# Two phases of a decoder step woven into one: input projections on two halves of the tokens, with the chunked recurrence running between them

## The chip, the cores and the metric

One core of a Trainium2 chip runs the kernel. The metric is the device time of one launch in microseconds, the median of the runs. Engines are named as in the profile: PE (matmuls, with PEld for its weight loads), DVE, ACT, POOL and SP, which here only issues DMAs. Each engine takes its instructions strictly in the order in which the program gives them to it, and waits on semaphores in that order.

## What is computed

One layer of a hybrid decoder, on 2048 prompt tokens and 64 sample tokens (8 sequences of 8), in float32.

```python
h = rmsnorm(x) * (1 + scale(c)) + shift(c)                 # 1024 features
qa, ka, va, za, qb, fb, ib, zb, ga, gb = split(h @ w_in)   # 72 tiles of 128 output columns
# branch A: dilated windowed attention, 3 groups x 8 heads, from qa, ka, va; times silu(za)
# branch B: recurrence, 4 heads, feature and value size 128:
f = lb + (1 - lb) * sigmoid(fb);  q = silu(qb)
S_t = diag(f_t) S_{t-1} + outer(1 - f_t, i_t);  o_t = S_t^T q_t
o_b = rmsnorm(o) * silu(zb)
y = x + gate * ((sigmoid(ga) * (A @ w_a) + sigmoid(gb) * (o_b @ w_b)) @ w_out)
```

Outputs are y, the new keys and values, and the final states of the recurrence.

## The kernel before

It runs five phases one after the other, each with its own buffers, and each ends only when its own stores have landed.

- `phase_input` normalises and modulates the tokens in six chunks of 352 columns and leaves h in SBUF for all 2112 tokens as a rounded part `h_high` and a remainder `h_low`. A product of two float32 numbers is made later from three products of such parts.
- `phase_project` multiplies h by 72 weight tiles. A job is one tile (two for the kinds `value` and `input`, whose output has tokens as rows). Jobs of the other kinds run over `CHUNKS` = 5 chunks of 448 or 384 columns; one chunk is a unit, `features(U)` (L490), of 8 x 3 = 24 matmuls into one of `BANKS` = 5 PSUM banks. A `rows(U)` unit (L500) is two blocks of 128 tokens, 48 matmuls of 256 columns. Weights come in half tiles ("pieces"): SP loads, ACT rounds (`split_high`, L535), POOL subtracts (`split_low`, L583), four pieces during each pair of tiles. Behind a unit of kind `q` or `k`, ACT squares it (L546), POOL splits the squares (L598, L600), PE sums them over the heads behind the next unit (`head_sums`, L512), ACT takes Ln and Exp, DVE scales. Behind a curved unit (`query`, `forget`, `z`, `gate`) ACT takes Exp, DVE adds one and takes the reciprocal. The results go to DRAM.
- `phase_mix` is the attention, with sample attention and joining woven in.
- `phase_hgrn` (L1278) is the recurrence: 4 heads x (4 steps of 512 tokens and one of 64 sample tokens). In a step DVE scans log f, forms a difference per level r (`difference`, L1339), ACT takes its Exp (`exponent`, L1357), POOL scales the keys (`scaled_keys`, L1362), DVE the queries (`scaled_queries`, L1374), PE multiplies them (`level_product`, L1381), and DVE picks what the level covers (`take_level`, L1397). There are levels 0 to 7 (0 to 3 in a sample step). Beside them PE turns the keys (`turn_keys`), makes the state's increments, the outputs (`outputs`) and the sum of their squares.
- `phase_tail` multiplies out both branches, merges and finishes.

What the phases hand over goes through DRAM. On each engine of `phase_project` the order is a loop over the units; what a loop does at unit U stands ahead of all that it does at U + 1.

Of the kernel before, what the change touches and what calls it, by code (L numbers as in the profile page):

```python
# [5 lines left out]
ALU = mybir.AluOpType  # L6
# [6 lines left out]
P = 128  # L13
# [31 lines left out]
def phase_input(nc, t, dr):  # L45


    TILES, MOD, WBUF, XBUF, POOL_KD = 24, 16, 5, 3, 4
    with ExitStack() as ctx:
# [4 lines left out]
        def sem(name):  # L54
# [12 lines left out]
        x_sb = [sb(f"x_sb{i}", [P, KD, TW], F32) for i in range(XBUF)]  # L67
        x_sq = sb("x_sq", [P, KD, TW], F32)
        pair = [sb(f"pair{i}", [P, 2, TW], F32) for i in range(2)]
        rstd = [sb(f"rstd{i}", [P, TW], F32) for i in range(2)]  # L70
# [11 lines left out]
            ("h_done", "s_done", "high_done", "low_a_done", "low_b_done"))  # L82
        gate, h_high, h_low = t["gate"], t["h_high"], t["h_low"]
        cols = lambda c: slice(c * TW, (c + 1) * TW)

        with nc.Block() as block:
            @block.sync
            def _(sp):
                def load_x(c):
                    if c >= XBUF:  # L90
                        sp.wait_ge(low_a_done, c - XBUF + 1)
                        sp.wait_ge(low_b_done, c - XBUF + 1)
                    sp.dma_start(x_sb[c % XBUF][:, :, :], dr["xT"][:, :, cols(c)]).then_inc(x_in[c % XBUF], 16)
# [24 lines left out]
                for c in range(XBUF, TCH):  # L118
                    load_x(c)
                for n in range(MOD + WBUF, TILES):  # L120
                    load_w(n)
                sp.dma_start(t["ident"][:, :], dr["ident"]).then_inc(ident_in, 16)
                sp.wait_ge(ident_in, 16)

            @block.tensor
            def _(pe):
                def sums(c):
# [3 lines left out]
                    for k in range(2):  # L131
                        mm = pe.matmul(ss_ps[c % 2][:, 0:TW], ones_d[:, :], pair[c % 2][:, k, :], start=(k == 0), stop=(k == 1))
# [20 lines left out]
            def _(act):  # L153
# [4 lines left out]
                def square(c):  # L158
# [3 lines left out]
                    act.activation(x_sq[:, :, :], x_sb[c % XBUF][:, :, :], ACT.Square).then_inc(sq_done, 1)  # L162

                def root(c):
# [5 lines left out]
                    act.activation(rstd[c % 2][:, :], ss_ps[c % 2][:, 0:TW], ACT.Ln, bias=t["eps"][:, 0:1]).then_inc(ms_done, 1)  # L170
                    act.wait_ge(ms_done, c + 1)
                    act.activation(rstd[c % 2][:, :], rstd[c % 2][:, :], ACT.Exp, scale=-0.5).then_inc(r_done, 1)

                def high(c):
                    act.wait_ge(h_done, KD * (c + 1))
                    if c == TCH - 1:
                        act.wait_ge(s_done, 2)
                    act.copy(h_high[:, :, cols(c)], x_sb[c % XBUF][:, :, :]).then_inc(high_done, 1)
# [20 lines left out]
            def _(pool):  # L199
                for c in range(TCH):  # L200
                    pool.wait_ge(high_done, c + 1)
                    pool.tensor_tensor(h_low[:, 0:POOL_KD, cols(c)], x_sb[c % XBUF][:, 0:POOL_KD, :], h_high[:, 0:POOL_KD, cols(c)],
# [1861 lines left out]
```

## Time and profile before

| | us |
|---|---|
| median of 3 runs (3475.37 to 3477.17) | 3477.08 |
| the profiled execution | 3473.88 |
| its span, first to last instruction | 3472.1 |
| PE busy | 3033.0 (87%) |
| PE weight loads | 2737.5 (79%) |
| DVE busy | 1518.9 (44%) |
| ACT busy | 840.6 (24%) |
| POOL busy | 679.0 (20%) |
| mean granted clock of PE | 0.925 |

A busy PE only says that a matmul is under way; the granted clock says at which of its two levels (1.00 is 2.4 GHz, 0.50 is 1.2 GHz). Below, a row of a timeline gives start, length, engine, line, operation, tiles, the number of instructions merged, and in brackets how long the engine had stood idle and what ended that. The starts of successive matmuls, not their lengths, give PE's pace, since they overlap.

### The profile page before, as it was taken

The numbers are of one execution on the slowest core, as the hardware profiler recorded it, in microseconds if no ns is written. First come the engines' busy times: TensorE is split into PE (matmuls) and PEld (weight loads), VectorE is DVE, ScalarE is ACT, GpSimd is POOL, SyncE is SP. The second block draws the span as 40 slices with busy tenths as digits, with TensorE's granted clock in tenths as the row PEclk, the third lists the DMA queues.
The fourth block names the chain that finished last, engine by engine and source line by source line (L and its number), as shares of the span: only waits on it lengthen the run. The fifth ranks groups of instructions, "written<-read, shape, count | busy, mean of one in ns | idle before, by whom it ended". The sixth has DMA issues, their size and how long they took to land. (4 is left out here: it accounts for less than half of the span.)

```text
span 3472.1 us, 45359 instructions
## 1 busy us (share of the span) xinstructions
PE 3033.0 (87%) x17964; PEld 2737.5 (79%) x17964; DVE 1518.9 (44%) x2895; ACT 840.6 (24%) x1646; POOL 679.0 (20%) x662
## 2 busy tenths in 40 slices
PE   7499999999999999999999689898555566569999
PEld 7499999999999999999998456666344545459999
DVE  2687111111111114876666334343466766644343
ACT  1311000013333332111111345344222222222010
POOL 0311111024454543111110002112022222222000
PEclk9999999999999999999999799897777767779999
DMA  5212223221212212221221868767322020035333
GB/s 178 91 59 75 75 57 76 64 69 63 78 66 78 83 55 90 75 75 59 75 72 51 304 222 263 259 210 255 112 88 76 1 76 26 1 124 166 111 120 97
DMA packets 246786, 362.19 MB, mean 104 GB/s; under 512 B 22704, under 2 KB 183728, under 8 KB 230192
## 3 DMA queue, kind: packets, MB, share of 16 engines
q1 hardware_dynamic: 239664, 350.64, 31.4%
q10 hardware_dynamic: 6912, 8.65, 0.7%
q8 instruction: 144, 2.36, 0.3%
q14 instruction: 66, 0.54, 0.0%
HBM read 237.45 MB, written 121.79 MB: 103 GB/s over the span
## 5 line engine op out<-in xcount | busy, mean ns | idle before, releaser
L495 PE MATMUL project_bank<-h_high,project_w_high 128*128 128x448 f32 (+1 forms) x2240 | 795.0, 355 | 28.3 <-POOL project_w_low L585 28.3
L496 PE MATMUL project_bank<-h_low,project_w_high 128*128 128x448 f32 (+1 forms) x2240 | 794.8, 355 | 0.0
L497 PE MATMUL project_bank<-h_high,project_w_low 128*128 128x448 f32 (+1 forms) x2240 | 794.7, 355 | 0.0
L495 PEld LDWEIGHTS project_bank<-h_high,project_w_high 128*128 128x128 f32 x2240 | 421.3, 188 | 53.7 <-issue 28.4
L496 PEld LDWEIGHTS project_bank<-h_low,project_w_high 128*128 128x128 f32 x2240 | 421.1, 188 | 25.5
L497 PEld LDWEIGHTS project_bank<-h_high,project_w_low 128*128 128x128 f32 x2240 | 421.1, 188 | 24.9
L585 POOL TENSOR_TENSOR project_w_low<-project_w_raw,project_w_high 128x512 fp32r<-128x512 f32 x144 | 185.0, 1290 | 771.6 <-ACT project_w_high L539 771.6
L509 PE MATMUL project_bank<-project_w_high,h_low 128*128 128x256 f32 x1088 | 307.9, 283 | 0.0
L508 PE MATMUL project_bank<-project_w_low,h_high 128*128 128x256 f32 x1088 | 307.9, 283 | 0.0
L507 PE MATMUL project_bank<-project_w_high,h_high 128*128 128x256 f32 x1088 | 307.9, 283 | 0.0
L642 DVE SCALAR_TENSOR_TENSOR project_out<-project_bank,project_gains,project_rstd 128x448 f32<-128x448 f32 (+2 forms) x120 | 89.0, 742 | 404.0 <-ACT project_rstd L556 404.0
L1394 PE MATMUL hgrn_l<-hgrn_x 128*128 128x128 f32 (+1 forms) x920 | 181.5, 365 | 85.4 <-DVE hgrn_x L1379 84.8
L1394 PEld LDWEIGHTS hgrn_l<-hgrn_x 128*128 128x128 f32 (+1 forms) x920 | 159.7, 265 | 110.3 <-DVE hgrn_x L1379 110.2
L564 ACT ACTIVATE project_out<-project_bank 128x448 f32<-128x448 f32 (+1 forms) x160 | 83.9, 524 | 627.7 <-PE project_bank L497 627.7
L1075 ACT ACTIVATE mix_probs<-mix_scores,mix_o_out 128x256 f32<-128x256 f32 (+1 forms) x384 | 157.0, 454 | 315.1 <-DVE mix_o_out L1158 303.0
L1158 DVE CUSTOM_DVE_ANT_0 mix_scores<-mix_s_head,mix_dist 128x256 f32<-128x256 f32 (+1 forms) x384 | 127.1, 364 | 224.3 <-PE mix_s_head L944 210.4
L655 DVE RECIPROCAL project_out<-project_out 128x448 f32<-128x448 f32 (+1 forms) x80 | 223.4, 2793 | 2.8
L653 DVE RECIPROCAL project_out<-project_out 128x448 f32<-128x448 f32 (+1 forms) x80 | 223.4, 2793 | 2.8
L965 PE MATMUL mix_o<-mix_v,mix_probsT 128*128 128x65 f32 x1200 | 168.4, 280 | 48.9 <-DVE mix_o_out L1165 48.7
L509 PEld LDWEIGHTS project_bank<-project_w_high,h_low 128*128 128x128 f32 x1088 | 208.9, 192 | 0.0
L508 PEld LDWEIGHTS project_bank<-project_w_low,h_high 128*128 128x128 f32 x1088 | 208.9, 192 | 0.0
L507 PEld LDWEIGHTS project_bank<-project_w_high,h_high 128*128 128x128 f32 x1088 | 208.9, 192 | 0.0
(188 smaller groups left out, 4642.7 us busy)
## 6 DMA issues: line engine op xcount, KB each, us to landing
mix_kv<-in_kT_c SPq DMA_DIRECT2D x24, 1024.0 KB, 7.5
mix_kv<-in_v_c SPq DMA_DIRECT2D x24, 1024.0 KB, 7.1
project_w_raw<-in_w_qkv SPq DMA_DIRECT2D x72, 256.0 KB, 4.9
scratch_gates<-project_out SPq DMA_DIRECT2D x16, 1056.0 KB, 4.5
tail_gates<-scratch_gates SPq DMA_DIRECT2D x48, 352.0 KB, 3.2
scratch_sums<-mix_o_out SPq DMA_DIRECT2D x48, 264.0 KB, 6.0
mix_rows<-scratch_sums SPq DMA_DIRECT2D x24, 528.0 KB, 7.0
scratch_v_rows<-project_out SPq DMA_DIRECT2D x24, 520.0 KB, 6.8
```

Of the source, the lines that this page charges most:

```text
L495: pe.matmul(dst, w_high[:, s, k, :], h_high[:, k, tok], start=(k == 0), stop=False)
L496: pe.matmul(dst, w_high[:, s, k, :], h_low[:, k, tok], start=False, stop=False)
L497: mm = pe.matmul(dst, w_low[:, s, k, :], h_high[:, k, tok], start=False, stop=(k == KD - 1))
L507: pe.matmul(dst, h_high[:, k, lo:lo + P], w_high[:, s:s + 2, k, :], start=(k == 0), stop=False)
L508: pe.matmul(dst, h_high[:, k, lo:lo + P], w_low[:, s:s + 2, k, :], start=False, stop=False)
L509: mm = pe.matmul(dst, h_low[:, k, lo:lo + P], w_high[:, s:s + 2, k, :], start=False, stop=(k == KD - 1))
L585: pool.tensor_tensor(w_part(w_low, p), w_raw[p % RAW][:, :, :], w_part(w_high, p), ALU.subtract).then_inc(w_low_done, 1)
L653: dve.reciprocal(e, e).then_inc(evac_done, 1)
L655: dve.reciprocal(e, e).then_inc(rec_done, 1)
L965: mm = pe.matmul(o_ps[:, h, :], probsT[n % 2][:, 2 * h + b, :], v_sb[a % 2][:, i + b - 1, h, :], start=(b == first), stop=(b == 1))
L1075: act.activation(probs[n % 2][:, h, first * P:], scores[n % 2][:, h, first * P:], ACT.Exp, scale=-1.0, bias=o_out[a % 2][:, i, h * 66 + 65 ...
L1394: mm = pe.matmul(l_ps[l % 2][0:w, c, 0:w], x, y, start=True, stop=True)
```

## The change

`phase_project` and `phase_hgrn` become one, `phase_weave`.

- Tokens are taken in two halves. `phase_input` makes the second half first (with the samples), in chunks of 384, 352 and 352 columns, stores its `h_high` and `h_low` to DRAM (`h_half`), and then makes the first half over it. All 72 tiles are projected on the first half (chunks of 512 columns, two per job), then `load_features` brings the second half back and all 72 are projected again on it (384, 352, 352). Every weight piece is loaded and split twice.
- Two feature jobs of a pair of tiles alternate chunk by chunk. The jobs that feed the recurrence stand first in each half; each later unit is a slot.
- The recurrence runs as 20 steps (`HSTEPS`): first the steps 0 and 1 of the four heads in the first half, then 2, 3 and the sample step in the second. A large step starts 13 slots behind the one before, a sample step holds 9. At place k of a step, each engine does a fixed piece of it, `recurrence(s, k)`.
- `BANKS` goes from 5 to 3, `RING` from 3 to 5; `high_squares` moves from POOL to DVE. The reciprocals of the curved units go: DVE clamps, ACT takes Exp and Ln, DVE takes a maximum, ACT takes Exp (of the negative).

```diff
-    RAW, RING, BANKS = 3, 3, 5
+    RAW, RING, BANKS = 3, 5, 3
+    HSTEPS = [(h, j) for h in range(BH) for j in (0, 1)] + [(h, j) for h in range(BH) for j in (2, 3, 4)]
...
+        for s, (h, j) in enumerate(HSTEPS):
+            if s in (0, 2 * BH):
+                T0.append(5 if s == 0 else HALF_SLOTS + 5)
+            else:
+                T0.append(T0[-1] + (13 if big(s - 1) else 9))
+        OUT_AT = lambda s: 10 if big(s) else 6
...
             @block.tensor
+                def recurrence(s, k):
+                    if k == 0:
+                        level_product(s, 0)
+                    if k == 1:
+                        turn_keys(s)
+                    if 2 <= k <= LEVELS[s] + 1:
+                        level_product(s, k - 1)
+                    if k == 6:
+                        increments(s)
+                    if k == OUT_AT(s):
+                        outputs(s)
+                    if k == OUT_AT(s) + 2:
+                        out_sums(s)
...
+                for U, (j, c) in enumerate(STEPS):
...
                     if U >= BANKS:
                         pe.wait_ge(evac_done, U - BANKS + 1)
+                    if U in slot_of:
+                        for s, k in active(slot_of[U]):
+                            recurrence(s, k)
+                    if kind in ROWS:
                         rows(U)
                     else:
                         features(U)
+                    if U and is_a("normed", U - 1):
                         head_sums(U - 1)
...
             @block.scalar
+                for U in range(len(STEPS)):
+                    if is_a("normed", U):
                         square(U)
+                    if is_a("curved", U):
+                        logarithm(U)
+                    if U and is_a("normed", U - 1):
                         root(U - 1)
+                    for p in pieces_at(U):
+                        split_high(p)
+                    if U in slot_of:
+                        for s, k in active(slot_of[U]):
+                            recurrence(s, k)
+                    if is_a("curved", U):
+                        sigmoid(U)
...
             @block.gpsimd
+                    if 1 <= k <= LEVELS[s]:
+                        r = k
+                        pool.wait_ge(e_done, before_levels[s] + r + 1)
...
+                        pool.tensor_tensor(x, y, d, ALU.mult).then_inc(xk_done, 1)
...
+                for U, (j, c) in enumerate(STEPS):
+                    if is_a("ones", U):
+                        ones_column(j, c // 2)
+                    if is_a("normed", U):
+                        low_squares(U)
+                    for p in pieces_at(U):
+                        split_low(p)
+                    if U in slot_of:
+                        for s, k in active(slot_of[U]):
+                            recurrence(s, k)
...
             @block.vector
+                for U in range(len(STEPS) + 1):
+                    if U and is_a("curved", U - 1):
+                        leave_curve(U - 1)
+                    if is_a("curved", U):
+                        clamp(U)
+                    if is_a("normed", U):
+                        high_squares(U)
+                    if U in slot_of:
+                        for s, k in active(slot_of[U]):
+                            recurrence(s, k)
+                    if U and is_a("normed", U - 1):
+                        norm(U - 1)
+                    if is_a("curved", U):
+                        larger(U)
+                    if U < len(STEPS) and JOBS[STEPS[U][0]][1] in ROWS:
                         copy_rows(U)
...
             phase_input(nc, t, dr)
-            phase_project(nc, t, dr)
+            phase_weave(nc, t, dr)
         phase_mix(nc, t, dr)
-        phase_hgrn(nc, t, dr)
         phase_tail(nc, t, dr)
```

On DVE the place k of a large step holds, among others, `take_level(s, k - 2)` for k of 3 to 9, then `scaled_queries(s, k)` for k of 1 to 7. `level_product(s, l)` on PE, which stands at place l + 1, waits for `scaled_queries(s, l)` and for POOL's scaled keys of level l, both of place l. `square`, `logarithm` (through `clamp`), `high_squares` and, behind it, `low_squares` at unit U wait for PE to have done unit U. `pieces_at(U)` gives two pieces at the first unit of a pair of tiles and one at the second and the third.

## Rows read from the trace of the kernel before

**Rows 1.** Page's first line; windows: us, PE busy, PEld, DVE, ACT, POOL, clock, DMA share, GB/s
```profile
span 3472.1 us, 45359 instructions
...
2509.07:3077.78 568.71, 330.99 (x1636) 275.28 (x1636) 363.40 (x798) 149.73 (x265) 133.57 (x164) 0.71 0.13 48
162.63:1905.67 1743.04, 1739.51 (x10224) 1660.76 (x10224) 697.53 (x620) 349.38 (x662) 413.74 (x440) 1.00 0.22 69
```

**Rows 2.** Timeline of SP: first DMA of the recurrence's phase, first DMA of the tail
```profile
2509.07 0.33 SPq L1629 DMA_DIRECT2D hgrn_level<-in_level  x1
...
3077.78 0.39 SPq L1703 DMA_DIRECT2D tail_w_raw<-in_w_br  x1
```

**Rows 3.** Timeline of PE in the recurrence: a level's product, outputs' sum of squares
```profile
2572.29 1.16 PE L1394 MATMUL hgrn_l<-hgrn_x 128*128 128x128 f32 x8 [2.05 <-DVE hgrn_x L1379]
...
2580.16 1.13 PE L1465 MATMUL hgrn_ss<-hgrn_sq,hgrn_ones_i 128*128 128x512 f32 x2 [0.69 <-ACT hgrn_sq L1488]
```

**Rows 4.** Timeline of PE: pace of 448 and of 384 columns; the unit ends at 802.16
```profile
801.95 0.37 PE L497 MATMUL project_bank<-h_high,project_w_low 128*128 128x448 f32 x1
802.16 0.37 PE L517 MATMUL project_ss<-project_sq_high,project_ones_r 128*128 128x448 f32 x1
...
808.12 0.33 PE L496 MATMUL project_bank<-h_low,project_w_high 128*128 128x384 f32 x1
808.30 0.33 PE L497 MATMUL project_bank<-h_high,project_w_low 128*128 128x384 f32 x1
```

**Rows 5.** The page's DMA issues: KB each, us from issue to landing
```profile
scratch_gates<-project_out SPq DMA_DIRECT2D x16, 1056.0 KB, 4.5
```

**Rows 6.** Timelines of ACT and POOL behind the unit that ends at 802.16
```profile
802.36 0.55 ACT L546 ACTIVATE project_sq<-project_bank 128x448 f32<-128x448 f32 x1 [3.22 <-PE project_bank L497]
802.80 0.63 ACT L554 ACTIVATE project_rstd<-project_ss,eps 128x448 f32<-128x448 f32 x1
803.46 0.58 ACT L556 ACTIVATE project_rstd<-project_rstd 128x448 f32<-128x448 f32 x1
...
802.97 0.56 POOL L598 CAST project_sq_high<-project_sq 128x448 fp32r<-128x448 f32 x1 [2.27 <-ACT project_sq L546]
```

**Rows 7.** Groups by line and shape in the projections: busy us, mean ns of one, idle before
```profile
L585 POOL TENSOR_TENSOR project_w_low<-project_w_raw,project_w_high 128x512 fp32r<-128x512 f32 x144 | 185.0, 1290 | 771.6 <-ACT project_w_high L539 771.6
L539 ACT CAST project_w_high<-project_w_raw 128x512 fp32r<-128x512 f32 x143 | 86.4, 611 | 333.6 <-PE project_bank L509 287.9 <-DMA project_w_raw<-in_w_qkv 34.0 <-DMA project_w_raw<-in_w_b 11.6
L600 POOL TENSOR_TENSOR project_sq_low<-project_sq,project_sq_high 128x384 fp32r<-128x384 f32 x48 | 48.8, 1016 | 3.9
L674 DVE COPY project_out<-project_bank 128x512 f32<-128x512 f32 x64 | 44.3, 692 | 322.4 <-PE project_bank L509 322.4
```

**Rows 8.** The same in the recurrence's phase
```profile
L1372 POOL TENSOR_TENSOR hgrn_x<-hgrn_keys,hgrn_d 128x256 f32<-128x256 f32 x112 | 86.0, 768 | 158.9 <-ACT hgrn_d L1360 140.1 <-PE hgrn_l L1394 18.9
L1409 DVE COPY_PREDICATED hgrn_att<-hgrn_level,hgrn_l 128x512 f32<-128x512 uint32 x112 | 81.4, 727 | 30.0 <-PE hgrn_l L1394 29.2 <-DVE hgrn_att L1409 0.3
...
L1372 POOL TENSOR_TENSOR hgrn_k_out<-hgrn_keys,hgrn_d 128x512 f32<-128x512 f32 x16 | 20.4, 1274 | 290.7 <-ACT hgrn_d L1360 196.0 <-DVE hgrn_keys L1522 94.7
...
L1488 ACT ACTIVATE hgrn_sq<-hgrn_o 128x512 f32<-128x512 f32 x16 | 9.6, 597 | 96.2 <-PE hgrn_o L1442 96.2
...
L1522 DVE TENSOR_SCALAR hgrn_keys<-hgrn_f 128x512 f32<-128x512 f32 x16 | 6.7, 418 | 0.0
```

**Rows 9.** Tail: PE's pause (timeline), then the clock (windows, columns of rows 1)
```profile
3120.46 0.40 PE L1738 MATMUL tail_ab<-tail_o_high,tail_wb_high 128*128 128x352 f32 x1 [1.83 <-POOL tail_wb_low L1772]
...
3118.00:3119.00 1.00, 0.62 (x4) 0.33 (x3) 0.34 (x1) 0.27 (x1) 1.00 (x1) 1.00 1.02 388
...
3121.00:3122.00 1.00, 1.00 (x5) 1.00 (x4) 0.13 (x1) 1.00 (x2) 0.31 (x1) 0.50 0.95 319
...
3124.00:3125.00 1.00, 1.00 (x8) 1.00 (x7) 0.00 (x0) 0.42 (x1) 0.07 (x1) 0.92 0.02 8
```

**Rows 10.** Writers and readers of the differences: duration ns min/median/max
```profile
L1355 DVE TENSOR_TENSOR hgrn_d<-hgrn_b_sum x124: 174/413/1483, 2526.8 to 3060.7; 128x256 f32<-128x256 f32 x112, 128x32 f32<-128x32 f32 x12
...
L1379 DVE TENSOR_TENSOR hgrn_x<-hgrn_q_neg,hgrn_d x124: 176/413/881, 2530.9 to 3061.4; 128x256 f32<-128x256 f32 x112, 128x32 f32<-128x32 f32 x12
```

More of the change, by code:

```diff
@@ L119, in _ @@
                     load_x(c)
+                    store_h(c - XBUF)
                 for n in range(MOD + WBUF, TILES):
@@ L123, in _ @@
                 sp.wait_ge(ident_in, 16)
+                for c in range(3):
+                    sp.wait_ge(h_stored[c], 32)
             @block.tensor
@@ new lines, in stores_of @@
+            return (1 + half,) if kind == "q" else (1,)
+        TILE, WEIGHTS, SLOT, FREE, AFTER = [], [], [], [], []
+        totals, slot = [0] * RING, 0
+        for job in JOBS:
+            TILE.append(len(WEIGHTS))
+            WEIGHTS += [weight(*job, i) for i in range(2 if job[1] in ROWS else 1)]
+            SLOT.append([]), FREE.append([]), AFTER.append([])
+            for n in stores_of(*job):
+                SLOT[-1].append(slot % RING)
+                FREE[-1].append(totals[slot % RING])
+                totals[slot % RING] += 16 * n
+                AFTER[-1].append(totals[slot % RING])
+                slot += 1
@@ new lines, in phase_weave @@
+        NPAIR = len(WEIGHTS) // 2
+        STEPS, pair_first, slot_of, jobs_of_pair = [], [], {}, []
+        for j in range(len(JOBS)):
+            if TILE[j] % 2 == 0:
+                jobs_of_pair.append([j] if JOBS[j][1] in ROWS else [j, j + 1])
+        slots = 0
+        for pair, js in enumerate(jobs_of_pair):
+            half = JOBS[js[0]][0]
+            pair_first.append(len(STEPS))
+            for c in range(4 + half if len(js) == 1 else len(CHUNKS_OF[half])):
+                for j in js:
+                    if j % len(ORDER) >= FIRST_JOBS:
+                        slot_of[len(STEPS)] = slots
+                        slots += 1
+                    STEPS.append((j, c))
@@ new lines, in phase_weave @@
+        HALF_SLOTS = min(slot_of[U] for U, (j, c) in enumerate(STEPS) if U in slot_of and JOBS[j][0])
+        UNIT = {x: U for U, x in enumerate(STEPS)}
+        NTH = {}
+        for what, test in (("normed", lambda j, c: JOBS[j][1] in NORMED), ("curved", lambda j, c: JOBS[j][1] in CURVED),
+                           ("order", lambda j, c: JOBS[j][2] and natural(*JOBS[j][:3])),
+                           ("ones", lambda j, c: JOBS[j][1] == "value" and c % 2 == 0)):
+            nth = 0
+            for U, x in enumerate(STEPS):
+                if test(*x):
+                    NTH[what, U] = nth
+                    nth += 1
@@ L476, in _ @@
+                for p in range(7):
                     load(p)
@@ L529, in _ @@
                         features(U)
-                    if U and normed(U - 1):
+                    if U and is_a("normed", U - 1):
                         head_sums(U - 1)
+                for T in range(slots, END):
+                    for s, k in active(T):
+                        recurrence(s, k)
             @block.scalar
@@ L622, in _, with high_squares @@
                         order_keys(U - 2)
+                for T in range(slots, END):
+                    for s, k in active(T):
+                        recurrence(s, k)
             @block.vector
             def _(dve):
+                def high_squares(U):
+                    n, w = NTH["normed", U], width(*STEPS[U])
+                    dve.wait_ge(sq_done, n + 1)
+                    if n:
+                        dve.wait_ge(ss_done, n)
+                    dve.tensor_copy(sq_high[:, 0:w], sq[:, 0:w]).then_inc(sq_high_done, 1)
```

1177 lines of the change are left out of this document (607 added, 570 removed).

## The prediction

> **What bounds the kernel now.** First the windows, one for each phase. In the projections PE is busy for 1739.5 of 1743.0 us at the full clock, while DVE, ACT and POOL are busy for 698, 349 and 414 us: PE alone sets that stage. In the phase of the recurrence nobody is full: PE 331 of 568.7 us at a mean clock of 0.71, DVE 363, ACT 150, POOL 134 [rows 1]. It is a chain that passes from DVE to ACT to POOL to PE and back. The intent is plain: this chain would fit under the projections. So the question is what it costs PE there, and that hangs on the order of the queues, since each engine runs its list strictly in order.
>
> **What goes.** SP issues the first DMA of the recurrence's phase at 2509.07 and the first of the tail at 3077.78 [rows 2]. The whole bracket, with its loading and its landing, goes: 568.7 us off the profiled execution's own time of 3473.9 us, which stands 3.2 us under the median of the runs.
>
> **What PE takes over.** A level's product (four float32 products) is issued in about 1.0 us at the full clock and the sum of squares takes some 0.9 [rows 3]. A large step has eight level products (8.0), the turning and the increments (0.95 each), outputs (eight products, 1.9) and the sum (0.85): 12.6 us, and 16 of them 202 us; four sample steps at some 5 us make 20. Sum 222 us. From the other side: 331 us busy at clock 0.71 is 235 us of full-speed work, overlaps counted in [rows 1]. I take 222.
>
> **Small terms.** The matmuls of the projections stay as many (120 per feature job) on as many columns. Their pace is 0.21 us for 448 columns and 0.173 to 0.18 for 384 [rows 4], 20 and 13 ns above columns over 2.4 GHz; for 512 columns I take 20 ns (0.233 us), which with 384 and 352 at 13 ns comes to -8 us in all; the ends are -28 and +11. The input phase now sends 8.9 MB to DRAM between its x loads; the nearest row gives 1056 KB in 4.5 us [rows 5], so some 38 us of transfers under its last 50 us, with the x chunks queued behind them: +10 (0 to +25). The start waits for four pieces where it waited for two, behind seven constants: +5. At the middle 6 MB come back behind the last units of the first half: +6 (3 to 15). The doubled weight pieces (144 more on POOL at 1.29 us, on ACT at 0.61 [rows 7]) take no time of PE by themselves; what they do to the chain is below. Together +13. Without any stall the sum would be 3473.9 - 568.7 + 222 + 13 = 3140 us.
>
> **What the order adds.** PE does slot T's recurrence products and then slot T's unit. `level_product` of place k + 1 needs the scaled keys (POOL) and queries (DVE) of place k. Those stand, in slot T's lists, behind `square` or `logarithm`, `high_squares` or `clamp`, `low_squares` and the pieces, and these wait for PE to have finished slot T's own unit. So they are never made under a unit; they begin when it ends, and PE's next instruction but the head sums waits for them. Behind PE's wait stands the next unit, ready but in order. That is a stall in every slot with a level product behind a feature unit.
>
> Its length, first half, kind q or k, from the end of the unit's issue: ACT starts 0.20 later (802.16 to 802.36) [rows 4, 6], squares 512 columns in 0.60, DVE rounds them in 0.42, POOL subtracts in 1.27 (the 512-column row), then scales keys in 0.77 [rows 8]; with hops of 0.05 PE starts at 3.47, less 0.46 of head sums: 3.0 us. With a piece in the slot, POOL must wait for ACT's rounding, which stands behind square, Ln and Exp (1.7 us in a row [rows 6], a little more at 512): 2.04 + 0.61 + 1.29 [rows 7] + 0.77 gives a stall of 4.4, and with two pieces 5.65. Over the four units of a pair: (5.65 + 4.4 + 4.4 + 3.0) / 4 = 4.4 us. Curved kinds, first half: without a piece the queries decide, 0.2 + clamp 0.69 (the nearest read of PSUM by DVE, L674) + level taken 0.73 + queries 0.41 [rows 7, 8, 10] = 2.05; with pieces behind Exp and Ln 4.95 and 6.25: mean 4.5. Second half (384 and 352 columns, `low_squares` 1.02 [rows 7], six units per pair): 2.7, 4.2, 5.5 give 3.7 for q and k; 1.9, 4.6, 5.9 give 3.5 for curved ones. Value jobs have nothing of theirs ahead of the recurrence, so no stall.
>
> A large step has eight such waits (turning the keys at place 1, half a us longer for a 512-column product on POOL, and levels 1 to 7), one for the outputs (last level taken, 1.5 us) and one for the sum (ACT's square behind the rest, 2.8 us) [rows 8]. That is 40 us per 13 slots in the first half for q and k, 41.5 for curved; in the second 34 and 33, and 16 to 17 for a sample step in 9 slots. The slots in work: first half 48 of q and k (148 us) and 40 curved (127); second half 72 (174) and 44 (103), at two large steps and one sample step per 35 slots. Sum 552 us. The operations' durations are measured, so I give this sum 20 per cent either way: 440 to 660.
>
> **The clock.** In the tail a pause of only 1.83 us in a dense stream was followed by a stretch at 1.2 GHz from 3120.7 to 3124.1, some 3.4 us, in the windows 1.00 before and 0.50 in it [rows 9]. A product behind a pause of 2.05 us stayed at the full clock in the recurrence [rows 3], so pauses of about 2 us go both ways; most of mine are 3 to 6. A dense stretch of 3.4 us at half clock loses 1.7 us. Pauses of that kind: 9 of 13 slots in the first half (88 slots, 61), 23 of 35 in the second (116 slots, 76); less the short ones of 2 us, say 125. 125 x 1.7 = 213 us. Bounds: nothing, and twice it.
>
> **The sum** is 3140 + 552 + 213 = 3905 us, against 3473.9 (medians differ by 3). The removed phase gives 568.7, of which 235 go back into PE's work and the small terms; the stalls and the clock cost more than twice the 335 us that are left. It breaks even where a slot in work loses 335 / 204 = 1.6 us on average; I find 2.7 in stalls alone.
>
> **Rivals.**
> - *The chain hides after all (faster).* If POOL and DVE had their level work ready before a unit ends, which the lists forbid for feature units and allow for value ones (54 of 274 slots), only PE's own work would stay: 3140 to 3250 us. It decides where the mean loss per slot is under 1.6 us. For it speaks that three engines are under half busy [rows 1]; against it the order, which idle time cannot mend. 8%.
> - *Stalls as reckoned, clock stays.* PE's units of 4 to 5.5 us between the pauses are denser than what the recurrence's phase had. Against it is the pause of 1.83 us [rows 9]. 3690 us, or 3600 with stalls at their lower end. 17%.
> - *A longer chain.* DVE's difference (median 413 ns) took up to 1483 ns, its query product up to 881 [rows 10], while POOL worked: one of the two engines waits out the other. In a slot the queries (two operands in SBUF) meet `low_squares` or a piece; if they wait, and POOL's keys behind them, each of some 150 waits grows by 0.4 us, +60; with clock stretches that come in pairs after the two-piece pauses, another +50 to +150: 4000 to 4150 us. 18%.
> - *The change does the same work but piece waits overlap with the unit* (weights early, POOL ahead): all stalls at their no-piece length, 2.0 to 3.0 us: 552 falls to 350, the clock's part to 150: 3640 us. Against it: the piece stands behind `square` and Exp on ACT in the same slot. 7%, within the reach of the lower end.
>
> On the port the Trainium skill speaks for the third rival: "SBUF — State Buffer", section "Who interferes with whom", has VectorE and GpSimd take a shared port pair for a whole instruction, the other blocked until it ends. The longest rows agree with it in kind (1483 against 413 ns), and by this rule the sum would be 3965 rather than 3905.
>
> **The numbers.** The forecast, 3905 us, has 50%. The range of 8 in 10 goes from 3620 to 4090: it takes in the clock that stays, most of the piece rival and half of the longer chain, and leaves out the faster case. A time within 0.2% (7 us, about what a measurement of this kernel can tell from no change) asks for a coincidence: 1%. Faster 9%, slower 90%.
>
> **What would show it.** In the changed profile: (1) no phase of the recurrence, 568.7 us gone; (2) windows over the slots of kinds q and k with PE 60 to 70 per cent busy, over value slots nearly full; (3) PE's idle time in front of the level product of 3 to 5 us a time, some 140 times, ended by POOL's scaled keys, and in curved slots without a piece by DVE's queries at about 2 us; (4) behind each `low_squares` or piece on POOL at once the keys; (5) the granted clock at 0.75 to 0.85 in these windows, full in value slots; (6) the tail and the attention as they were. I am wrong if PE is idle for under 1.6 us a slot, if POOL's keys end ahead of the unit of their slot, or if the clock stays at 1.00 through pauses of 3 us.

## The result, and the profile after

The changed kernel takes 3893.4 us (median of 4 runs, 3890.1 to 3897.5) against 3477.1 us for the kernel before beside it: a ratio of 1.119, 95% interval 1.117 to 1.122. It is slower by 416 us. The forecast was 3905 us in a range of 3620 to 4090.

The page of the changed kernel first. Its profiled execution has a span of 3894.0 us against 3472.1 [rows 1], so 421.9 us are to be found.

```profile
span 3894.0 us, 47078 instructions
...
PE 3131.9 (80%) x17964; PEld 2780.1 (71%) x17964; DVE 1318.1 (34%) x3014; ACT 1077.6 (28%) x2109; POOL 812.7 (21%) x690
...
PE   7399986776776778999776776767779889868999
...
PEclk9999997888888889999888888888889898779999
```

The projections kept PE full before [rows 1]. Now PE's digits are sixes and sevens over two long stretches, and the granted clock has eights in the same slices. The nines ahead of each stretch are the first jobs and the value jobs of a half.

Windows by phase, the changed kernel and then the kernel before (columns as in rows 1). The first ends where SP sends the first DMA behind the input phase, the third is the attention, the last the tail. The clock of 1.00 in the first row of each is no reading (see the last section).

```profile
0.00:168.36 168.36, 96.68 (x408) 89.98 (x408) 75.13 (x81) 38.05 (x26) 25.39 (x10) 1.00 0.56 181
168.36:2889.56 2721.20, 2161.95 (x11860) 1973.67 (x11860) 861.21 (x1541) 739.62 (x1394) 684.45 (x634) 0.89 0.23 72
2889.56:3499.00 609.44, 499.79 (x3392) 345.65 (x3392) 238.01 (x1172) 244.37 (x613) 62.52 (x30) 0.85 0.69 229
3499.00:3894.00 395.00, 373.44 (x2304) 370.80 (x2304) 143.76 (x220) 55.55 (x76) 40.34 (x16) 0.97 0.41 130
```
```profile
0.00:154.87 154.87, 96.84 (x408) 90.04 (x408) 74.81 (x81) 38.06 (x27) 25.63 (x10) 1.00 0.45 139
154.87:1910.00 1755.13, 1739.51 (x10224) 1660.79 (x10224) 698.05 (x624) 352.51 (x666) 416.37 (x442) 1.00 0.23 70
1910.00:2509.07 599.07, 492.62 (x3392) 340.87 (x3392) 237.93 (x1172) 244.92 (x613) 62.56 (x30) 0.86 0.70 232
```

The input phase grew by 13.5 us, the projections by 966.1, and the recurrence's 568.7 are gone. Attention and tail together are 11 us longer; their waits are as before, their clock is 0.85 and 0.97 where it was 0.86 and 0.98. In the woven phase PE is idle for 559 us, 20 of them at its two ends, where it was idle for 15.6 in all before. What it waits for is in its list of waits (us in total, times, longest):

```profile
PE weave_l L720 <- POOL weave_x L958: 348.4, 79, 8.1
PE weave_kd L729 <- POOL weave_k_out L951: 53.8, 13, 6.5
...
PE weave_kd L771 <- issue: 34.4, 14, 3.2
...
PE weave_l L720 <- DVE weave_out L1008: 27.9, 5, 5.8
PE weave_l L720 <- DVE weave_x L1099: 26.7, 14, 3.2
...
PE weave_o L756 <- issue: 18.4, 13, 1.6
...
PE weave_bank L680 <- issue: 11.3, 1, 11.3
PE weave_kd L729 <- ACT weave_hrstd L889: 7.8, 3, 2.9
PE weave_kd L771 <- ACT weave_hsq L884: 6.9, 3, 2.8
PE weave_l L742 <- DVE weave_att L1112: 3.4, 4, 0.9
```

L720 is the level product, L729 the turning of the keys, L756 the outputs, L771 the sum of squares. Without L680 (the half switch) these are 148 pauses and 528 us, all of them ahead of a product of the recurrence and none ahead of a unit. The five put down to L1008 belong to the first kind: in all five POOL's keys ended 0.10 us before PE went on (in one of them at 664.19, DVE's norm at 664.27 and PE at 664.29), and the product does not read what the norm writes.

One such slot, without a piece, in the first half; PE, ACT, DVE and POOL in order of time, in brackets the idle time ahead:

```profile
646.40 0.39 PE L702 MATMUL weave_ss<-weave_sq_high,weave_ones_r 128*128 128x512 f32 x1
...
647.23 0.43 DVE L990 CAST weave_sq_high<-weave_sq 128x512 fp32r<-128x512 f32 x1 [8.95 <-ACT weave_sq L824]
647.57 0.73 DVE L1112 COPY_PREDICATED weave_att<-weave_level,weave_l 128x512 f32<-128x512 uint32 x1
647.73 1.27 POOL L933 TENSOR_TENSOR weave_sq_low<-weave_sq,weave_sq_high 128x512 fp32r<-128x512 f32 x1 [10.40 <-DVE weave_sq_high L990]
...
648.18 1.10 DVE L1099 TENSOR_TENSOR weave_x<-weave_q_neg,weave_d 128x256 f32<-128x256 f32 x1
648.97 0.90 POOL L958 TENSOR_TENSOR weave_x<-weave_keys,weave_d 128x256 f32<-128x256 f32 x1
...
650.08 2.05 PE L720 MATMUL weave_l<-weave_x 128*128 128x128 f32 x8 [3.06 <-POOL weave_x L958]
```

The unit ends at 646.40, where PE turns to the head sums. DVE had been idle for 8.95 us and POOL for 10.40: they could have scaled keys and queries long before (ACT's exponents for them were there at 638.3), but the rounding and subtracting of this slot's squares stands ahead in their lists and waits, through ACT's `square`, for the slot's unit. POOL scales the keys right behind the low squares, and PE, idle for 3.06 us, goes on at once.

Windows over the first half's value slots, its q and k slots and its gates, and over q and k slots of the second:

```profile
400.00:516.00 116.00, 116.00 (x974) 115.52 (x973) 45.25 (x77) 20.17 (x35) 32.58 (x37) 1.00 0.34 88
520.00:1050.00 530.00, 386.37 (x1560) 312.86 (x1559) 181.42 (x242) 138.25 (x239) 164.34 (x131) 0.84 0.19 59
1160.00:1480.00 320.00, 229.37 (x932) 185.11 (x930) 76.86 (x150) 91.70 (x159) 57.13 (x51) 0.85 0.18 61
1870.00:2470.00 600.00, 434.90 (x2247) 415.76 (x2246) 209.49 (x390) 160.73 (x332) 190.50 (x185) 0.85 0.20 60
```

Where nothing of the unit's own stands ahead of the recurrence (value slots), PE is full at the full clock with the recurrence running in it. Everywhere else it is 72 to 73 per cent busy at 0.84 to 0.85.

### The profile page after: what moved, and what is told of

It is laid out like the page before. It is cut to its first block and busy times, and to the rows that moved or that the text cites. A ratio compares the mean times of both kernels' runs of the same rounds, so it can differ in the third digit from the quotient of the medians.

```text
span 3894.0 us, 47078 instructions
## 1 busy us (share of the span) xinstructions
PE 3131.9 (80%) x17964; PEld 2780.1 (71%) x17964; DVE 1318.1 (34%) x3014; ACT 1077.6 (28%) x2109; POOL 812.7 (21%) x690
## 5 line engine op out<-in xcount | busy, mean ns | idle before, releaser
L680 PE MATMUL weave_bank<-h_high,weave_w_high 128*128 128x352 f32 (+2 forms) x2240 | 881.4, 393 | 42.3 <-POOL weave_w_low L921 31.0
L681 PE MATMUL weave_bank<-h_low,weave_w_high 128*128 128x352 f32 (+2 forms) x2240 | 847.4, 378 | 0.0
L682 PE MATMUL weave_bank<-h_high,weave_w_low 128*128 128x352 f32 (+2 forms) x2240 | 841.7, 376 | 0.0
L921 POOL TENSOR_TENSOR weave_w_low<-weave_w_raw,weave_w_high 128x512 fp32r<-128x512 f32 x288 | 377.1, 1321 | 1092.0 <-ACT weave_w_high L817 1089.5
L680 PEld LDWEIGHTS weave_bank<-h_high,weave_w_high 128*128 128x128 f32 x2240 | 474.1, 212 | 87.2 <-issue 47.1
L720 PE MATMUL weave_l<-weave_x 128*128 128x128 f32 (+1 forms) x920 | 180.6, 357 | 403.0 <-POOL weave_x L958 348.4
L681 PEld LDWEIGHTS weave_bank<-h_low,weave_w_high 128*128 128x128 f32 x2240 | 469.7, 210 | 42.4 <-issue 4.7
L682 PEld LDWEIGHTS weave_bank<-h_high,weave_w_low 128*128 128x128 f32 x2240 | 463.6, 207 | 42.4
L720 PEld LDWEIGHTS weave_l<-weave_x 128*128 128x128 f32 (+1 forms) x920 | 156.3, 256 | 435.0 <-issue 297.0
L692 PE MATMUL weave_bank<-weave_w_high,h_high 128*128 128x256 f32 x1088 | 311.7, 286 | 0.0
L693 PE MATMUL weave_bank<-weave_w_low,h_high 128*128 128x256 f32 x1088 | 307.9, 283 | 0.0
L694 PE MATMUL weave_bank<-weave_w_high,h_low 128*128 128x256 f32 x1088 | 307.9, 283 | 0.0
```

The source lines that it names most:

```text
L680: pe.matmul(dst, w_high[:, i, k, :], h_high[:, k, tok], start=(k == 0), stop=False)
L681: pe.matmul(dst, w_high[:, i, k, :], h_low[:, k, tok], start=False, stop=False)
L682: mm = pe.matmul(dst, w_low[:, i, k, :], h_high[:, k, tok], start=False, stop=(k == KD - 1))
L692: pe.matmul(dst, h_high[:, k, lo:lo + P], w_high[:, i:i + 2, k, :], start=(k == 0), stop=False)
L693: pe.matmul(dst, h_high[:, k, lo:lo + P], w_low[:, i:i + 2, k, :], start=False, stop=False)
L694: mm = pe.matmul(dst, h_low[:, k, lo:lo + P], w_high[:, i:i + 2, k, :], start=False, stop=(k == KD - 1))
```

## The experiments

The theory has two parts: the order of the lists makes the stalls (528 us), and the stalls lower PE's clock (228 us, from stretches at 1.2 GHz that make 587 us of the phase, with PE busy in 456 of them). The rivals: POOL and DVE are too loaded or hold each other up, whatever the order; the pieces cost nothing by themselves; the clock falls for a reason of its own. All runs stand against the kernel before on the same chip.

| run | what | median us (range) | ratio to before (95%) |
|---|---|---|---|
| e1_behind | PE's products behind the unit | 3150.9 (3149.0 to 3153.0) | 0.904 (0.901 to 0.907) |
| e2_pieces_last | pieces behind the recurrence's work | 3638.5 (3634.2 to 3638.6) | 1.043 (1.040 to 1.047) |
| e3_others_ahead | ACT, POOL, DVE do the recurrence first | 3154.4 (3149.5 to 3159.6) | 0.905 (0.902 to 0.908) |
| e4_filler | PE's idle time filled | 3711.2 (3710.0 to 3717.7) | 1.065 (1.062 to 1.068) |
| e5_no_recurrence | recurrence left out | 2912.6 (2908.4 to 2915.2) | 0.837 (0.835 to 0.839) |
| e6_behind_pieces_last | e1 and e2 | 3126.1 (3117.9 to 3134.4) | 0.899 (0.896 to 0.902) |
| e7_and_early_load | e6, h loaded earlier | 3124.1 (3109.5 to 3124.7) | 0.897 (0.894 to 0.900) |
| e8_pool_ahead | POOL alone does the recurrence first | 3548.2 (3547.1 to 3562.1) | 1.021 (1.018 to 1.024) |
| e9_late_stores | e7, stores of h later | 3114.1 (3109.8 to 3133.1) | 0.897 (0.894 to 0.900) |

**e1_behind.** On PE:

```diff
-                    if U in slot_of:
-                        for s, k in active(slot_of[U]):
-                            recurrence(s, k)
                     if kind in ROWS:
                         rows(U)
                     else:
                         features(U)
                     if U and is_a("normed", U - 1):
                         head_sums(U - 1)
+                    if U in slot_of:
+                        for s, k in active(slot_of[U]):
+                            recurrence(s, k)
```

> One edit: in PE's list of a slot the recurrence's products stand behind the unit and its head sums, not ahead of them; the lists of ACT, POOL and DVE stay. Theory (the stall comes from the order: PE's product of slot T+1 waits, ahead of unit T+1, for keys and queries that ACT, POOL and DVE can only make once unit T has ended): the 3.0 to 6.5 us that the keys take behind a unit's end now lie under the next unit (5.4 us and the head sums in the first half, some 4.1 in the second). Of 528 us of PE's waits at most 40 stay, behind two-piece slots and in the second half; of 228 us of clock loss at most 30. 3893 - 488 - 198 = 3207; range 3150 to 3260, faster than the kernel before (3477). Rival (the lists of the other engines are too long or hold each other up at their port, so that PE waits wherever its products stand): PE idle for over 300 us and over 3600.

3150.9 us, at the lower end of what was expected. The window over the whole phase, from PE's first product to its last, and the waits in it:

```profile
181.26:2142.89 1961.63, 1934.67 (x11860) 1800.44 (x11860) 867.07 (x1533) 734.54 (x1385) 688.03 (x630) 0.99 0.31 99
```
```profile
PE weave_l L720 <- POOL weave_x L958: 11.1, 11, 1.9
PE weave_kd L729 <- POOL weave_k_out L951: 2.7, 2, 2.5
```

The same 11860 products, with 15.3 us of stalls (1.5 of them ahead of a unit) where there were 528, and 13 us of clock loss where there were 228. The other engines' lists were not touched. A slot with two pieces, at the same kind of unit:

```profile
601.80 1.31 POOL L933 TENSOR_TENSOR weave_sq_low<-weave_sq,weave_sq_high 128x512 fp32r<-128x512 f32 x1 [3.45 <-DVE weave_sq_high L990]
...
603.09 2.88 POOL L921 TENSOR_TENSOR weave_w_low<-weave_w_raw,weave_w_high 128x512 fp32r<-128x512 f32 x2
...
605.93 0.92 POOL L958 TENSOR_TENSOR weave_x<-weave_keys,weave_d 128x256 f32<-128x256 f32 x1
...
607.28 0.39 PE L702 MATMUL weave_ss<-weave_sq_high,weave_ones_r 128*128 128x512 f32 x1
...
607.74 1.05 PE L720 MATMUL weave_l<-weave_x 128*128 128x128 f32 x8
```

The keys are as late behind their unit as ever (the unit ends near 600.5, the keys 6.4 us later at 606.85), but PE comes to the product at 607.74, behind the next unit, with no idle time ahead of it. So the chain fits under one unit; it only had to be given one. The rival that load or the port sets the wait, whatever the order, falls.

**e2_pieces_last.** On ACT, and on POOL with `split_low`:

```diff
-                    for p in pieces_at(U):
-                        split_high(p)
                     if U in slot_of:
                         for s, k in active(slot_of[U]):
                             recurrence(s, k)
+                    for p in pieces_at(U):
+                        split_high(p)
```

> One edit on ACT and POOL: the weight pieces of a slot are rounded and subtracted behind its recurrence work, not ahead of it. PE's order stays as in the changed kernel. Theory: every wait takes its length without a piece, that is for level products some 3.35 us (q, k) and 1.93 (curved) in the first half, 2.77 and 1.79 in the second, as the changed kernel's no-piece slots show. Summed over the slots the waits fall from 528 to about 350 us, and with fewer long pauses the clock's part from 228 to 150 to 200: 3640 to 3700, likeliest 3670. Rival (pieces cost nothing by themselves, the chain of DVE sets the waits): 3850 or more.

3638.5 us, 1.5 below the expected range. The two groups of its level products in the list of waits:

```profile
PE weave_l L720 <- POOL weave_x L958: 166.2, 56, 4.7
PE weave_l L720 <- DVE weave_x L1099: 77.5, 42, 3.2
```

All stalls together are 346 us (350 expected) and the clock's loss is 147. Level products behind first-half q and k units waited 3.35, 3.25 and 3.05 us with 0, 1 and 2 pieces in the slot, against 3.35, 4.67 and 5.80 in the changed kernel. 42 of the 98 level products now wait for DVE's queries, where no piece hides them any more. The pieces were worth 181 us of stall and 81 of clock, a third of the damage; the rest is the order around the unit. This run also does what the prediction's fourth rival supposed, all stalls at their length without a piece, and takes the time that it gave, 3640 us.

**e3_others_ahead.** On ACT (POOL with `low_squares`, DVE with `leave_curve`, `clamp` and `high_squares` in the same manner):

```diff
+                    if U in slot_of:
+                        for s, k in active(slot_of[U]):
+                            recurrence(s, k)
                     if is_a("normed", U):
                         square(U)
...
                     for p in pieces_at(U):
                         split_high(p)
-                    if U in slot_of:
-                        for s, k in active(slot_of[U]):
-                            recurrence(s, k)
```

> The order on PE stays (products ahead of the unit); instead ACT, POOL and DVE do a slot's recurrence work ahead of everything that waits for the slot's unit (square, Exp and Ln, clamp, rounding, low squares, pieces). Theory: the same stall vanishes from the other side, since keys and queries are made under the unit of their own slot: PE's waits under 60 us, the clock's loss under 40: 3150 to 3260, likeliest 3200. What could stay is DVE, where the norm of unit T-1 (1.16 us, behind ACT's Ln and Exp) stands ahead of the queries of slot T+1: up to 1 us in slots of q and k of the second half. Rival (it is where PE's products stand that matters, whatever the others do): over 3600.

3154.4 us, level with e1_behind, with PE's order as in the changed kernel. Stalls are 20 us (expected under 60), clock loss 10. Four fifths of what is left lie in the second half. The longest (up to 2.6 us) stand behind curved units with a piece, which the expectation had not named. So neither PE's place nor the others' is wrong by itself; the pair was: PE asks ahead of a unit for what the others make behind it.

**e4_filler.** On PE, ahead of the recurrence's products of a slot that holds a level product or the turning of keys, with n from 3 to 24 by half, kind and pieces of the slot before:

```diff
+                    for i in range(n):
+                        pe.matmul(bank[U % BANKS][:, :], w_high[:, TILE[j] % 4, i % KD, :], h_high[:, i % KD, 0:CH], start=True, stop=True)
```

> The changed kernel with idle time of PE filled: ahead of the level products and the turning of the keys that follow a feature unit, PE does 3 to 24 products of 512 columns whose result the unit behind them overwrites, 0.227 us each, sized 0.4 us or more below the shortest pause of that kind (by half, kind and pieces of the slot before). Nothing waits for them. Theory of the clock (it falls because PE pauses for 3 to 6 us, and gives 228 us of loss in stretches at 1.2 GHz): the lengths of the slots stay, PE's pauses shrink to under 1.5 us, nearly all low stretches go, and the time falls by 150 to 230 us to 3670 to 3740, though PE does some 400 us more work. Rival (the clock falls for another reason, such as the products of 128 columns or the load on other engines): no gain, 3890 or more.

3711.2 us: 182 us faster with 1482 products more. Window over the phase, and one pause on PE (its L720 and L796 are the level product and the filler):

```profile
182.58:2713.97 2531.39, 2334.23 (x13342) 2095.34 (x13342) 862.10 (x1533) 734.95 (x1385) 684.03 (x630) 0.98 0.24 76
```
```profile
624.75 3.79 PE L796 MATMUL weave_bank<-h_high,weave_w_high 128*128 128x512 f32 x16
629.29 1.16 PE L720 MATMUL weave_l<-weave_x 128*128 128x128 f32 x8 [0.76 <-POOL weave_x L970]
```

The pause is still 4.5 us from the head sums to the level product, but PE is idle for 0.76 of it. The clock over the phase is 0.98 instead of 0.89, its loss 48 us instead of 228, and the phase is 170 us shorter. The stalls did not move: 186 us of idle time and 336 of filler make 522. So the clock's part is real, follows from PE's idling, and is some 180 to 230 us. Busier records are not faster work: PE shows 92 per cent busy here in a kernel slower than the one before.

**e5_no_recurrence.** `active` returns an empty list, and four copies in DRAM stand for the results; the recurrence and what is computed from it are left out.

> The changed kernel with all of the recurrence's slots left out on every engine (no level products, keys, states or outputs; four plain copies in DRAM put something where its results would stand), so that the projections on two halves of the tokens stand alone. It sizes the terms under the stalls. Theory: input phase, start, half switch and pace are as in the run with the products behind the unit (3151), and PE's recurrence is the forecast's 222 us at the full clock, or 208 if the -26 us that 512 columns at 0.227 us give is the only miss of that sum; the 15 us of waits and 13 of clock left there go too. 3151 - 15 - 13 - 215 = 2908, range 2895 to 2925. Rival (the products of 128 columns partly hide in the stream of the units, PE's share is 160 to 190 us): 2930 to 2965.

2912.6 us. PE in the phase, this run:

```profile
181.43:1906.89 1725.46, 1714.82 (x10224) 1605.04 (x10224) 428.72 (x737) 601.77 (x1121) 522.86 (x466) 1.00 0.32 101
```

The same 10224 products as before the change took 1739.5 us then [rows 1] and take 1712 now at the full clock (1714.8 less 2.8 at the half switch): the pace on 512 columns gives 27.5 us back. e1_behind has 1921.7 us of full-clock work (1934.7 less 12.9), so PE's recurrence is 210 us. The rival of 160 to 190 us falls.

**e8_pool_ahead.** The edit of e3_others_ahead on POOL alone.

> The changed kernel, PE's products ahead of the unit; on POOL alone the slot's recurrence work is put ahead of low squares and pieces. ACT and DVE stay behind their unit's work. Theory (each engine's own list gates): POOL's keys are then made under the unit and PE waits for DVE's queries alone, about 2.4 us behind a q or k unit (0.2 + square 0.6 + rounding 0.42 + level taken 0.73 + queries 0.42) and 2.0 behind a curved one, whatever the pieces; the turning of the keys waits for nothing; outputs and sum as before. 98 level products x 2.1 + 61 = 267 us of waits instead of 528. Of pauses of 2.0 to 2.6 us about two in three were followed by 3.4 us at 1.2 GHz, so the clock's part is some 85 to 120 instead of 228: 3893 - 261 - 125 = 3507, range 3450 to 3570, next to the kernel before (3477). Rival (DVE is held up by POOL at their port once both work at once, or ACT's exponents of the slot before come late): 3600 or more.

3548.2 us, inside the range but 41 above its middle. Its waits:

```profile
PE weave_l L720 <- DVE weave_x L1099: 193.5, 97, 3.3
...
PE weave_kd L729 <- ACT weave_hrstd L889: 40.3, 16, 4.0
```

POOL is out of the waits but for one, and 97 level products wait for DVE: 2.31, 2.32 and 2.61 us behind q and k units of the first half with 0, 1 and 2 pieces (2.4 expected), 1.9 behind curved ones (2.0 expected). What was missed is the turning of the keys: it does not only need POOL's keys, it also waits for `hlog_done` of the step before, which ACT makes in the slot before, behind `square`, Ln and Exp and the rounding of the pieces. That is the 40.3 us. Each engine's own list is a gate, and opening one shows the next: POOL, then DVE, then ACT. With 298 us of stalls and 107 of clock this run also lies where the forecast's break-even puts it: 405 us lost against 334 to gain, 71 slower than before; measured, 67. (The forecast wrote 335; its own 568.7 less 235 is 334.)

**e6_behind_pieces_last, e7_and_early_load, e9_late_stores.** e6 has both edits of e1 and e2. e7 moves the first load of the second half's h on SP to the head of its slot's list; e9 moves it one slot further and puts the six stores of h in the input phase behind its loads:

```diff
                 for c in range(XBUF, TCH):
                     load_x(c)
-                    store_h(c - XBUF)
                 for n in range(MOD + WBUF, TILES):
                     load_w(n)
+                for c in range(XBUF, TCH):
+                    store_h(c - XBUF)
```

> Both edits that helped: PE's products of a slot behind its unit, and on ACT and POOL the weight pieces behind the slot's recurrence work. Theory: the 15 us of waits that the products behind the unit still had stood behind one and two pieces in the second half, and go; so do the low stretches that follow them: 3151 - 14 - 8 = 3129, range 3115 to 3145. Rival (a piece that comes late on POOL now delays the low squares of the next slot or the weights of the next pair): 3150 or more.

3126.1 us, where 3129 was expected; the stalls of the recurrence fell from 15.3 us to 1.6. No rival sign: low squares and weights are in time.

> As the run before, and the load of the second half's first chunk of h stands at the head of its slot's list on SP, ahead of the store and of the weight loads, behind whose wait for POOL it was issued at 1092.4 us where its columns were free some 10 us earlier. PE paused 11.6 us for it. Theory (the half switch is set by SP's order): the pause falls to 1 to 4 us and the time by 7 to 11 us below the run without this edit, 3120. Rival (it is set by what DRAM gives, 6 MB in some 18 us): within 3 us of the run without it.

The time is 3124.1 against 3126.1 us, which the two ranges cannot tell apart, and the expected 7 to 11 us did not come. The trace shows why: the first chunk's load was issued 5.2 us ahead of PE's pause (1.1 in e1_behind), because a weight load in the list before it waited for POOL until 1083.19, and the pause fell only from 11.3 to 7.0.

> The run before (products behind the unit, pieces last, early load) with two edits that size the two small terms at the ends of the sum. In the input phase the six stores of h to DRAM (8.9 MB) stand behind all loads of that phase, not between the loads of x. And the load of the second half's first chunk stands one slot earlier in SP's list: it was issued at 1083.56, behind a weight load that waited for POOL until 1083.19, though its columns were free at some 1078. Theory (both terms are SP's order, with PE or the phase waiting for what is queued): the first DMA behind the input phase comes at 156 to 160 us, where it was 165.3 to 168.4 (154.87 before the change); PE's pause at the half switch falls from 7.0 to 1 to 3 us. Together 3124 - 9 - 5 = 3110, range 3100 to 3120. Rival (DRAM's rate sets both: 8.9 MB in the first phase and 9 MB around the switch take their time wherever they stand in the list): 165 us and 6 us as they were, 3124.

3114.1 us. SP's issues in e9, first DMA behind the input phase and the chunk's load, and the pause on PE that is left:

```profile
158.25 0.33 SPq L520 DMA_DIRECT2D weave_ones_h<-in_ones_h  x1
...
1070.77 0.58 SPq L532 DMA_DIRECT2D h_high<-scratch_h_half  x1
```
```profile
PE weave_bank L681 <- DMA h_low<-scratch_h_half: 3.8, 1, 3.8
```

The input phase ends at 158.25 (156 to 160 expected; 168.36 in the changed kernel, 165.3 to 168.0 in the other versions with its input phase), and of the half switch 5.1 us are left (3.8, and 1.3 put down to issue) where 1 to 3 were expected. So the order of SP's list sets most of the first term (3.4 of 13.5 us are left over 154.87); of the second it sets about half, and what remains is mostly a wait for the transfer itself, whose rate was not tested further. e9 is the fastest version, 10 per cent below the kernel before and 20 below the changed one.

## Why the prediction was right

Term by term, in the profiled execution:

| term | forecast us | measured us | from |
|---|---|---|---|
| the recurrence's phase | -568.7 | -568.7 | windows |
| PE's recurrence, full clock | +222 | +210 | e1 against e5 |
| pace of the projections | -8 | -27.5 | e5 against before |
| input phase | +10 | +13.5 | SP's first DMA, 168.36 against 154.87 |
| start | +5 | +6.4 | PE's first product behind it |
| half switch | +6 | +11.3 | waits |
| stalls | +552 | +527.7 | waits |
| clock | +213 | +240 | PE busy 2162 less 1922; by the low stretches 228 |
| attention, tail, hops | 0 | +9 | the rest |
| sum | +431 | +422 | |

**The reading of the lists** was the step on which the sign hung, and it held: in the slot of 646.40 the level's keys stand behind `low_squares` on POOL and are made at once when it ends. Condition and time of the first rival were right too: where POOL and DVE had their work ready before a unit ended (e3_others_ahead), or PE came a unit later for it (e1_behind), the time was 3151 to 3154 us, in the 3140 to 3250 it gave; the change as it stands does neither.

**The stalls by kind.** Means of the level products' waits, forecast and then measured, with 0, 1 and 2 pieces in the slot: first half q and k 3.0, 4.4, 5.65 and 3.35, 4.67, 5.80; curved 2.05, 4.95, 6.25 and 1.93, 5.00, 6.47; second half q and k 2.7, 4.2, 5.5 and 2.77, 4.20, 5.96; curved 1.9, 4.6, 5.9 and 1.79, 4.51, 5.87. Each is a sum of four to seven durations from rows of before. By group of slots, forecast and measured: 148 and 146 us, 127 and 118, 174 and 167, 103 and 96. Outputs waited 1.4 us (1.5) and sums 2.4 (2.8).

**The clock** came out right in size and wrong in form. The forecast had 125 stretches of 3.4 us. There were 109 stretches of 5.4 us on average: 56 of 6.8 us and 50 of 3.4. Of the pauses of 1.0 to 1.6 us none of 15 was followed by a stretch at 1.2 GHz, of those of 1.6 to 2.0 us 4 of 16, of those of 2.0 to 3.2 us 28 of 39 (mostly 3.4 us), of those of 3.2 to 4 us 6 of 8, of those above 4 us all 67 (5.5 to 7.9 us on average, and part of each lies in the pause, where it costs nothing). [rows 9] had shown one pause of 1.83 us and one stretch of 3.4. It was the short end of a pattern. Fewer stretches and longer ones cancelled, which is luck: 125 x 1.7 = 213 against 109 x 2.1 = 228. (The 12 us between the 228 and the 240 of the table, which compares PE's busy time with that of e1_behind, are not split by any run.) The rival in which the clock stays was priced at 3690 us, and e4_filler, where it nearly does, took 3711.

**The longer chain** exists and is small. Here DVE's two differences took 1.50 and 1.48 us beside POOL's low squares and piece, against a median of 413 ns [rows 10]; ACT's exponents start only behind them, and the level product waited 6.27 us instead of 4.4:

```profile
617.68 1.39 POOL L933 TENSOR_TENSOR weave_sq_low<-weave_sq,weave_sq_high 128x512 fp32r<-128x512 f32 x1 [9.83 <-DVE weave_sq_high L990]
...
617.86 1.50 DVE L1090 TENSOR_TENSOR weave_d<-weave_b_sum 128x256 f32<-128x256 f32 x1
...
619.28 1.48 DVE L1091 TENSOR_TENSOR weave_d<-weave_b_sum 128x256 f32<-128x256 f32 x1
...
620.79 0.63 ACT L871 ACTIVATE weave_d<-weave_d 128x512 f32<-128x512 f32 x1 [1.89 <-DVE weave_d L1091]
...
621.84 1.28 POOL L958 TENSOR_TENSOR weave_x<-weave_keys,weave_d 128x256 f32<-128x256 f32 x1
...
623.23 1.62 PE L720 MATMUL weave_l<-weave_x 128*128 128x128 f32 x6 [6.27 <-POOL weave_x L958]
```

But the differences mostly have a slot to spare. Over all 98 level products the measured waits lie only 9 us above the forecast's, not 60. The Trainium skill has, in "SBUF — State Buffer", section "Who interferes with whom", that VectorE and GpSimd share a port pair under an exclusive lock, and that a VectorE instruction with two inputs in SBUF contends with a GpSimd one that reads SBUF. These rows agree with it in kind (1.50 us where the median is 0.41); the time of 3965 us that the forecast gave for it did not come.

**Sizes that were off.** The pace: for 512 columns 0.233 us was assumed and the trace shows 0.227 at the full clock, which over 2688 products is 17 of the 19.5 us between -8 and -27.5. PE's recurrence was 12 us less. The half switch was 5 us more, since the load stood behind a weight load's wait on SP, a queue whose order was not followed there. The signs: PE was 72 to 73 per cent busy where 60 to 70 was said, since a slower clock also counts as busy; the granted clock 0.84 to 0.85 in a range of 0.75 to 0.85. Attention and tail were not quite as they were: 11 us, of which some 8 are PE's work at 1.2 GHz in the attention (48 us of such loss against 41). e4_filler's attention, with a loss of 41 us, is as short as before from PE's first product to its last (587 us), so this part is the clock's own spread and not the change's.

## What to carry to other kernels

When a chain is woven into a dense stream, idle engines don't show that it is hidden. For each product that the dense engine issues ahead of a block, ask in which slot its inputs are made and what stands ahead of them in that engine's list; if that waits for the block before, the block hides nothing and every slot pays the chain's length. One block of distance between making and using repays it, on whichever side it is put, and it cost nothing here (3893 against 3151 us by moving three lines). And a stall on TensorE is dearer than its length: here each us of it cost 0.4 us more in clock.

## What the runs showed of the hardware

- Of the 109 stretches at 1.2 GHz 68 begin inside a pause already: in 48 of the 67 pauses above 4 us the clock fell 0.6 to 4 us before PE went on.
- PE's idling brings this about and not the load elsewhere: 1482 products whose results nobody uses took the loss from 228 to 48 us.
- The profile shows a clock of 1.00 up to the first change that it recorded, and that is no reading. The kernel before has its first recorded change at 168.2 us, and the same instruction on the same 448 columns is longer ahead of it than behind it:

```profile
167.62 0.57 PE L496 MATMUL project_bank<-h_low,project_w_high 128*128 128x448 f32 x1
168.51 0.36 PE L496 MATMUL project_bank<-h_low,project_w_high 128*128 128x448 f32 x1
```

  The starts are 0.37 us apart up to there and 0.20 behind it, about the ratio of its two levels; in the changed kernel they are 0.427 apart up to 185.4 us and 0.227 behind it, on 512 columns. In e9_late_stores the first recorded change came early, and its input phase is shown at 0.63, with PE busy for 93.7 us in 408 instructions, where the changed kernel is shown at 1.00 with 96.7. The sum of squares over 352 columns that starts near 50 us took 2.69 us in e9, where 0.50 is recorded, and 2.69 us in the kernel before and in the changed one, where 1.00 is shown. So the input phase ran at 1.2 GHz in all three, but for 3.4 us near 37 us in e9. It would also account for two executions of e1_behind that lie within 1 us of each other with mean clocks of 0.962 and 0.940.
